# Sparse attention of eight samples: page loads issued from two queues, and value products with the two operands exchanged

**Trace summary.** One profiled execution on the slowest core, in us unless ns is written; L12 is line 12 of the kernel. 1 busy time (PEld: TensorE's weight loads), 2 busy tenths in 40 slices (PEclk: granted clock), 3 DMA queues, 4 the chain that ended last, 5 costly groups with the idle time before them and its releaser, 6 DMA issues.

```text
span 3536.9 us, 49494 instructions
## 1 busy us (share of the span) xinstructions
PE 3134.7 (89%) x19987; PEld 2923.8 (83%) x19987; DVE 1276.0 (36%) x1976; ACT 1008.0 (28%) x1711; POOL 334.9 (9%) x332
## 2 busy tenths in 40 slices
PE   4998857899999999998789688987499999999998
PEld 3998836698999999997678476775279899999998
DVE  3211663333322322341031677774133332232331
ACT  4212432324211111130431666663022331111110
POOL 0000020000000100100000244442000010010010
PEclk7999878899999999998799789998679999999999
DMA  4110022111111111112210000002211111111113
GB/s 145 43 42 24 1 77 74 60 48 36 47 48 48 42 48 48 45 45 81 90 59 25 1 1 1 2 1 61 83 60 42 42 47 48 42 47 49 48 40 121
DMA packets 63143, 169.11 MB, mean 48 GB/s; under 512 B 7334, under 2 KB 27923, under 8 KB 61859
## 3 DMA queue, kind: packets, MB, share of 16 engines
q1 hardware_dynamic: 60060, 157.29, 13.8%
q10 hardware_dynamic: 2920, 9.56, 0.8%
HBM read 153.02 MB, written 17.99 MB: 48 GB/s over the span
## 4 chain that ended last, share of the span: by engine, by line
PE 67%; DVE 6%; SPq 3%; ACT 3%; issue 3%; DVEq 2%; DMA 1%; POOL 0%; POOLq 0%; ACTq 0%
PE ps L343 55%; PE ps L2276 1%; PE ps L2573 1%; SPq L2522 1%; PE ps L2233 1%; PE ps L2220 1%; PE ps L1768 1%; SPq L2521 1%; PE ps L2222 1%; PE ps L509 1%; PE ps L1361 1%; SPq L1740 1%; SPq L1739 0%; DVE jf L2387 0%; PE ps L1328 0%
## 5 line engine op out<-in xcount | busy, mean ns | idle before, releaser
L343 PE MATMUL ps<-h_hi,w_hi 128*128 128x344 f32 (+1 forms) x3424 | 742.9, 324 | 70.4 <-DVE w_lo L299 22.5
L343 PE MATMUL ps<-h_lo,w_hi 128*128 128x344 f32 (+1 forms) x3424 | 737.5, 322 | 0.0
L343 PE MATMUL ps<-h_hi,w_lo 128*128 128x344 f32 (+1 forms) x3424 | 733.0, 321 | 0.0
L343 PEld LDWEIGHTS ps<-h_hi,w_hi 128*128 128x128 f32 x3424 | 584.4, 190 | 76.5 <-issue 63.6
L343 PEld LDWEIGHTS ps<-h_lo,w_hi 128*128 128x128 f32 x3424 | 587.7, 191 | 0.0
L343 PEld LDWEIGHTS ps<-h_hi,w_lo 128*128 128x128 f32 x3424 | 577.4, 189 | 0.0
L299 DVE TENSOR_TENSOR w_lo<-w_raw,w_hi 128x1024 fp32r<-128x1024 f32 (+1 forms) x202 | 303.2, 1501 | 322.7 <-ACT w_hi L293 319.4
L293 ACT ACTIVATE w_hi<-w_raw 128x1024 fp32r<-128x1024 f32 (+1 forms) x202 | 208.6, 1033 | 470.8 <-PE ps L343 454.2
L1561 POOL TENSOR_TENSOR f_silu<-f_silu,nb_r 128x1032 f32<-128x1032 f32 x44 | 106.9, 2431 | 1848.1 <-ACT f_silu L1525 1848.1
L1483 DVE TENSOR_TENSOR xT<-xT,ps 128x1032 f32 (+1 forms) x64 | 78.7, 1230 | 448.0 <-PE ps L343 448.0
L343 PE MATMUL ps<-hid_hi,w_hi 128*128 128x344 f32 x1056 | 223.9, 320 | 0.0
(11 more groups left out here) (491 smaller groups left out, 3730.7 us busy)
## 6 DMA issues: line engine op xcount, KB each, us to landing
w_raw<-w_gu SPq DMA_DIRECT2D x88, 512.0 KB, 3.4
w_raw<-w_dn SPq DMA_DIRECT2D x32, 448.0 KB, 3.3
w_raw<-w_a SPq DMA_DIRECT2D x27, 512.0 KB, 3.5
w_raw<-w_o SPq DMA_DIRECT2D x16, 512.0 KB, 3.5
w_raw<-w_dn SPq DMA_DIRECT2D x16, 512.0 KB, 3.4
pages<-cmp SPq DMA_DIRECT2D x64, 128.0 KB, 2.4
both<-slc SPq DMA_DIRECT2D x64, 128.0 KB, 2.4
w_raw<-w_b SPq DMA_DIRECT2D x9, 512.0 KB, 3.4
```

The lines of the kernel that those rows point to most:

```text
L343: mm = pe.matmul(ps[:, 3 * slot + c, 0:cut], w[:, slot, k * P:(k + 1) * P], a[:, k, c * cut:(c + 1) * cut], start=(k == 0 and w is w_hi an ...
```

**Old kernel.**

| What | us |
|---|---|
| median of 3 runs (3542.19 to 3548.82) | 3545.53 |
| the profiled execution itself | 3539.03 |
| its span in the trace | 3536.9 |
| sample stage, first transfer to first matmul of the next stage | 2431.67 to 2607.51 |
| of it: until the matmul of the last sample's keys ends | 2533.9 |
| of it: value products, first to last | 2551.49 to 2605.2 |

**Computes.**

```python
o_cmp, p_cmp = cmp_branch(q, qpos, ctx['ck'], ctx['cv'], ctx['c_end'], table)   # 63 compressed rows
idx = select_blocks(p_cmp, qpos, ctx['n_slc'])                                  # 8 of 17 blocks of 64
o_slc = slc_branch(q, qpos, idx, ctx['fetch'], table)                           # keys and values by page_table
o_win = win_branch(q, q_pos0, ctx['wkv'], ctx['wpos0'], table)                  # last 512 rows
o = gates[:, :, 0] * o_cmp + gates[:, :, 1] * o_slc + gates[:, :, 2] * o_win
```

**Patch.** Two edits, both in the sample stage.

First, the eight pages of a sample are split: SP issues pages 0 to 3 and the window keys, ACT issues pages 4 to 7 and the window values. Both wait on the same `y_s` for the buffer. ACT issues for samples 0 and 1 before its first copies, and for samples 2 to 7 behind the first exponential, ahead of the second. PE's wait for eight pages is unchanged.

Second, in the value products the operands are exchanged: 12 columns of probabilities are the weights and the value tile of 128 columns moves. The result of a sample is 12 x 128, four samples to a PSUM bank. ACT copies each bank (12 x 512) into the start of `sp_`, which is free by then; PE turns the eight pieces into one 128 x 96 tile; ACT writes `mix` with 4 copies in place of 12.

```diff
-                for pg in range(8):
-                    v = sp.value_load(pt2[0:1, b * 8 + pg:b * 8 + pg + 1], min_val=0, max_val=A["slc"].shape[0] - 1)
-                    sp.dma_start(page_to(b, pg), A["slc"][v]).then_inc(y_k[b % 2], 16)
+                snsa_pages(sp, b, 0)
                 sp.dma_start(kTw[:, b % 2, :], A["win_k"][b]).then_inc(y_w[b % 2], 16)
-                sp.dma_start(vs_w[:, b, :, :], A["win_v"][b]).then_inc(y_v, 16)
+
+        def snsa_pages(eng, b, half):
+            for pg in range(4 * half, 4 * half + 4):
+                v = eng.value_load(pt2[0:1, b * 8 + pg:b * 8 + pg + 1], min_val=0, max_val=A["slc"].shape[0] - 1)
+                eng.dma_start(page_to(b, pg), A["slc"][v]).then_inc(y_k[b % 2], 16)
...
-                o = ps[:, 0, b * NH:(b + 1) * NH]
+                o = ps[0:NH, b // 4, (b % 4) * P:(b % 4 + 1) * P]
                 cols = slice(b * NH, (b + 1) * NH)
-                pe.matmul(o, cv_s[:, b, :], spc[:, cols], start=True, stop=False)
+                pe.matmul(o, spc[:, cols], cv_s[:, b, :], start=True, stop=False)
                 for br in range(2):
-                    pe.matmul(o, vnw[:, br, :], pnd[:, br, cols], start=False, stop=False)
+                    pe.matmul(o, pnd[:, br, cols], vnw[:, br, :], start=False, stop=False)
                 for t in range(12):
                     v = both[:, v_of(b, t):v_of(b, t) + P] if t < 8 else vs_w[:, b, t - 8, :]
-                    mm = pe.matmul(o, v, spt[:, t, cols], start=False, stop=(t == 11))
+                    mm = pe.matmul(o, spt[:, t, cols], v, start=False, stop=(t == 11))
+                if b % 4 == 3:
+                    mm.then_inc(y_x, 1)
+            for b in range(NB):
+                if b % 4 == 0:
+                    pe.wait_ge(y_nc, 2 + b // 4)
+                mm = pe.transpose(ps[:, 4, b * NH:(b + 1) * NH], sp_[0:NH, b * P:(b + 1) * P], C("ident", NH, 0, NH))
             mm.then_inc(y_x, 1)
 
         def snsa_act(act):
+            def pages(b):
+                if b >= 2:
+                    act.wait_ge(y_s, b - 1)
+                snsa_pages(act, b, 1)
+                act.dma_start(vs_w[:, b, :, :], A["win_v"][b]).then_inc(y_v, 16)
+            act.wait_ge(y_ld, 16)
+            pages(0)
+            pages(1)
...
+            for b in range(2, NB):
+                pages(b)
...
-            act.wait_ge(y_x, 1)
-            for h in range(NH):
-                p0, g = 64 * (h % 2), h // 6
-                act.activation(mix[p0:p0 + 64, h // 2, SEQ:N], ps[64 * g:64 * g + 64, 0, h:h + NH * (NB - 1) + 1:NH], ACT.Copy)
+            for half in range(2):
+                act.wait_ge(y_x, half + 1)
+                act.activation(sp_[0:NH, 512 * half:512 * half + 512], ps[0:NH, half, :], ACT.Copy).then_inc(y_nc, 1)
+            act.wait_ge(y_x, 3)
+            o3 = ps[:, 4, 0:R].rearrange("p (b g k r) -> p g r k b", b=NB, g=2, r=2)
+            for g in range(2):
+                for r in range(2):
+                    act.activation(mix[64 * r:64 * r + 64, 3 * g:3 * g + 3, SEQ:N], o3[64 * g:64 * g + 64, g, r], ACT.Copy)
```

**Estimate beforehand.** SP's issuing was taken to bound the page loop, TensorE's 1.2 GHz clock the products. Gains 36.1 + 23.8 - 0.2 = 59.7 us off the profiled 3539.03 give 3479.3; 6.5 to the median makes 3485.8, called 3485, range 3470 to 3506.

**After the run.** The kernel now needs 1.6% less time.

The changed kernel takes 3485.15 us, median of four runs (3484.61 to 3486.27); the kernel before took 3543.86 us on the same chip (3539.53 to 3548.82). The ratio is 0.9837, 95% interval 0.9826 to 0.9849: 59 us less. The prediction was 3485, range 3470 to 3506.

A forecast was written before the change was run, and what follows sets the result against it.

The forecast's parts named there:

- gain of the key loop: Sample stage, page loop: two issuing queues end sample 7's key products at 2497.8 instead of 2533.9, 36.1 us less.
- gain of the products: Value products: exchanged operands raise the clock to 2.4 GHz, 53.8 us become 30.0, a gain of 23.8.
- tail: Behind the value products: copy, hops, four transposes and four copies take 2.4 us against 2.19, a loss of 0.2.
- behind the stage: Next stage starting at a higher clock: counted as nothing, though it could give 1 or 2 us.
- order of limits: Page loop: first products ahead of sample 0, then two-buffer rounds of 13.9 us, then the queue at 11.8 a round.
- size of a round: Page loop, two samples: issue 5.9, landing 3.4, key products 4.4 and hops 0.2, together 13.9 us.
- the far bound of 1.80 a page: ACT's page issue: 1.80 us at worst in place of SP's 1.30, about 7.8 us a sample.
- A pass: Value products: one pass of 128 moving columns takes 0.113 us at the high clock, 27.1 us for 240.
- The cold start: Start of the value products: some 4.4 us at the low clock before the rise, costing 2.2 us.
- (a): Value products: clock stays at 1.2 GHz, gain 1 to -4 us there, time 3510; chance 0.07.
- (b): Page loop: pages hardly speed up as issues serialize or transfers slow each other, total gain 38, time 3508; chance 0.08.
- (c): ACT's page loop: ACT issues pages far more slowly than SP; at 6 us a page, time 3585; chance 0.03.

The follow-up runs named there:

- pages alone: Changed kernel with the value products put back to the old operands, pages still split between SP and ACT; 3509.43 us, ratio 0.9899.
- products alone: Changed kernel with all pages put back on SP's queue, value products still exchanged; 3520.0 us, ratio 0.9940.
- the idle products: Changed kernel plus 13 unused TensorE matmuls ahead of the transposes and two ahead of the value products; 3484.57 us, ratio 0.9836.

**Why the prediction was right, point by point.**

The time was predicted as 3485 and came to 3485.15. That is closer than the working deserves: the terms carried errors of 0.4 to 2.5 us that offset each other in part.

| term | predicted | measured |
|---|---|---|
| gain of the key loop | 36.1 | 35.7 |
| gain of the products | 23.8 | 21.9 |
| tail | -0.2 | +0.3 |
| behind the stage | 0 | +2.5 |
| sum | 59.7 | 60.5 |

**Key loop.** The order of limits was right: sample 0 by the products ahead of it (first key product 13.9 us behind t0; 14.1 forecast), then rounds of two buffers, with the queue just below. The size of a round was off in every term. It was put at 13.9 us: 5.9 for issue, 3.4 for landing, 4.4 for key products, 0.2 for hops. From the first page of sample 2 to that of sample 4 it took 14.36: 4.50 to the issue of the window keys (2459.21 to 2463.71), 4.26 until TensorE starts (2467.97), 4.85 for the key products (to 2472.82) and 0.75 to the next page (2473.57). Landing, products and hops were put too low. The issue was put too high, because its 5.9 holds the 0.6 us of the window keys' issue, and the landing row, counted from the start of that issue, holds them too. The window keys landed in 4.1 us (3.8 to 4.6); 4.6, the longest of the pages too, is just above the 4.4 that the prediction had named as a sign of being wrong, and no more came of it. The next round took 14.05. Sample 0 had ended 0.7 us later than put, the rounds ran over, and in the last of them the products took 5.4 us at a low clock: sample 6 ended 63.0 us behind t0 where 60.2 was put. Sample 7 gave nearly all of this back: it ended 3.5 us behind sample 6 where 5.9 was put, its three products taking 2.8 us at the high clock. That is luck. In the kernel before they took 4.5, so 1.7 of the 35.7 us gained are the clock's and not the queues'. ACT's price was SP's, as taken, and the far bound of 1.80 a page was not needed. The choice of the round as the bound is shown by the kernel with four buffers, which gains 8.9 us more in the key loop (10.6 up to the start of the last sample's products).

By the Trainium skill, "DMA: Bandwidth & Descriptors", section "Issuing engines are not separate DMA queues", a second issuing engine saves an issue time that is usually small. The trace of "pages alone" disagrees for this case: 35.9 us of the stage went with the issue time alone.

**Products.** The mechanism was right and is shown by three kernels: old form at 0.50 (pages alone), new form at 1.00 behind the first sample (products alone, from 2563 to 2588), old weights with a wide moving operand at 1.00 too (128 columns). Two sizes were off. A pass was put at 0.113 us, from lines 1124 and 1328, and the short products at 0.7 us more, together 27.8. Eight samples at 3.57 are 28.6, 0.119 a pass: the sixteen passes of line 2575 run at 0.109 (2532.68 - 2530.93 over 16), but the six short ones ahead of them take 0.90 us a sample (2530.93 - 2530.03), 0.15 a pass. The cold start was put at 2.2 us, from a rise after 4.4 us (line 1124 rather gives 4.6: a clock of 0.95 over 515 to 520 leaves half a microsecond at the low level, and the line starts at 510.89); the whole first sample ran at the low clock, 6.70 against 3.57, so 3.1, and the idle products took away just these. In the other traces of the new form without idle products the first sample took 5.5 to 6.6 us, so this term comes out anywhere from 1.9 to 3.1. The two are 1.7 of the 1.9 us missing.

**Tail and next stage.** The tail gained 0.3 us where a loss of 0.2 was put: the four transposes that remain behind the copy took 0.41 us in place of 0.9. Behind the stage the prediction counted nothing and named 1 or 2 us as possible. It was 2.5 in the two profiled executions. "Products alone" also has 926.5 us behind the stage and "pages alone" 930.4, against 929.4 before; all kernels with the new products lie at 926.1 to 928.1. But the two with old operands whose clock was high at the end lie at 928.8 and 930.0. So whether it is the clock with which the next stage starts stays open; no kernel changed only that.

**From the profile to the median.** The sum of 59.7 was taken off the profiled execution and its distance of 6.5 us to the median added back. In the new profile the stage starts 7.6 us later than in the old one, so the spans differ by 52.9 us (60.5 - 7.6), while the medians differ by 58.7. A single pair of profiled executions can't give the total gain of this kernel to better than some 10 us; the parts of the stage tell more, though not all alike: the middle, where nothing was changed, repeats within 0.02 us in nine of ten traces (17.8 in the tenth), while the key loop of two buffers with pages on both queues lay between 65.3 and 69.9 in six executions.

**Rivals.** (a), a clock that stays low, did not come, but "pages alone" shows its price: 3509.43 us, forecast 3510. (b) fell with the DMA share of 0.64. (c) fell with ACT's 561 ns a page beside SP's 548.

**What to carry to other kernels.**

When one queue issues back to back and the transfer engines are at 0.4, share the issues between two queues, then look at once for the next limit: here it was the two-buffer round, worth 9 us more. Look at the granted clock stage by stage: products that load wide weights and move few columns kept TensorE at 1.2 GHz although it never paused, and exchanging the operands was worth 22 of 54 us at an unchanged count of passes. Issue what is needed last only when the transfers that the path waits for have landed.

**What the runs showed of the hardware.**

- With 128 weight columns and 96 moving, the clock rose only after 2565, over 45 us after the products began at 2519, in the traced run, and the times of the four runs differ by 27 us, where those of all other kernels differ by 2 to 16. With 128 moving it rose at the end of the first sample in the traced run.
- At the high clock 128 weight columns beside 128 moving took 0.131 us a pass (3.93 / 30), 12 weight columns 0.119; at the low clock the first sample took 7.23 and 6.70 us.
- Eight transfers of 256 KB issued from ACT beside SP's last pages held these up: the longest page landing was 7.8, 6.6 and 6.4 us in three kernels that did so, and 4.2 and 4.0 us where the same transfers were issued later.
